# The first two weight units of a twin transformer block side by side, and its first norm by a split sum with Ln and Exp

**Trace summary.** How to read it: one execution, slowest core, us unless ns; L and a number is a source line. 1 busy time by engine, 2 the same in 40 slices (tenths; PEclk the granted TensorE clock), 3 DMA queues, 4 the chain that set the end, 5 groups by cost and what they waited for, 6 DMA issues and landing times. The chain is left out here.

```text
span 2077.2 us, 26460 instructions
## 1 busy us (share of the span) xinstructions
PE 2069.9 (100%) x9514; PEld 1680.8 (81%) x9514; DVE 784.6 (38%) x1290; ACT 774.3 (37%) x1062; POOL 852.6 (41%) x360
## 2 busy tenths in 40 slices
PE   9999999999999999999999999999999999999999
PEld 7888888777777888888888888888878878888887
DVE  5222211666873432222215322211588863222200
ACT  5222323344444442223323332232677754222221
POOL 2444445333322444444454444454322344444543
PEclk9999999999999999999999999999999999999999
DMA  5233233422221232332232323333344432333332
GB/s 175 92 101 101 92 111 101 143 83 63 71 71 60 93 102 91 101 101 94 98 116 91 98 90 100 101 103 110 103 134 130 125 104 91 100 101 98 105 106 77
DMA packets 64383, 209.11 MB, mean 101 GB/s; under 512 B 7936, under 2 KB 8960, under 8 KB 64320
## 3 DMA queue, kind: packets, MB, share of 16 engines
q1 hardware_dynamic: 62912, 205.49, 30.9%
q10 hardware_dynamic: 1408, 2.78, 0.4%
HBM read 193.69 MB, written 2.10 MB: 94 GB/s over the span
## 5 line engine op out<-in xcount | busy, mean ns | idle before, releaser
L431 POOL TENSOR_TENSOR w_lo<-raw,w_hi 128x1024 fp32r<-128x1024 f32 x356 | 852.4, 2408 | 1205.8 <-ACT w_hi L941 1041.6
L474 PE MATMUL ps<-xn_hi,w_hi 128*128 128x512 f32 x1912 | 752.4, 393 | 1.8 <-DVE xn_lo L1315 1.6
L476 PE MATMUL ps<-xn_hi,w_lo 128*128 128x512 f32 x1912 | 745.0, 390 | 0.0
L475 PE MATMUL ps<-xn_lo,w_hi 128*128 128x512 f32 x1912 | 745.0, 390 | 0.0
L474 PEld LDWEIGHTS ps<-xn_hi,w_hi 128*128 128x128 f32 x1912 | 359.2, 188 | 81.2 <-issue 6.1
L476 PEld LDWEIGHTS ps<-xn_hi,w_lo 128*128 128x128 f32 x1912 | 359.3, 188 | 75.7
L941 ACT ACTIVATE w_hi<-raw 128x1024 fp32r<-128x1024 f32 (+1 forms) x362 | 366.7, 1044 | 141.5 <-PE ps L476 131.5
L475 PEld LDWEIGHTS ps<-xn_lo,w_hi 128*128 128x128 f32 x1912 | 359.5, 188 | 72.7 <-issue 0.5
L1276 DVE TENSOR_TENSOR scratch<-ps,rstd 128x512 f32<-128x512 f32 x200 | 137.8, 690 | 576.9 <-PE ps L476 576.5
L475 PE MATMUL ps<-h_lo,w_hi 128*128 128x512 f32 x704 | 273.9, 389 | 0.0
L474 PE MATMUL ps<-h_hi,w_hi 128*128 128x512 f32 x704 | 273.9, 389 | 0.0
(11 more groups left out here) (201 smaller groups left out, 1405.7 us busy)
## 6 DMA issues: line engine op xcount, KB each, us to landing
raw<-weights SPq DMA_DIRECT2D x358, 512.0 KB, 3.4
k_hi_twice<-sb_k_hi SPq DMA_DIRECT2D x31, 128.0 KB, 2.3
k_lo_twice<-sb_k_lo SPq DMA_DIRECT2D x31, 128.0 KB, 2.3
x_sb<-x_t SPq DMA_DIRECT2D x8, 256.0 KB, 5.8
bias<-rel ACTq DMA_DIRECT2D x1, 2048.0 KB, 8.8
q_both<-sb_q_hi SPq DMA_DIRECT2D x16, 128.0 KB, 2.2
q_both<-sb_q_lo SPq DMA_DIRECT2D x16, 128.0 KB, 2.3
out_t<-x_sb SPq DMA_DIRECT2D x7, 256.0 KB, 4.4
```

What stands on the lines that cost most here:

```text
L431: nc.gpsimd.tensor_tensor(w_lo[s][:, :, :], raw[s][:, :, :], w_hi[s][:, :, :].bitcast(F32), ALU.subtract).then_inc(S["lo_done"], 1)
L474: pe.matmul(to, w_hi[s][:, k, :], hi, start=opens, stop=False)
L475: pe.matmul(to, w_hi[s][:, k, :], lo, start=False, stop=False)
L476: last = pe.matmul(to, w_lo[s][:, k, :], hi, start=False, stop=ends)
```

**Starting point.**

| what | value |
|---|---|
| median of 3 executions | 2078.49 us (2077.95 to 2079.7) |
| profiled execution, its own time | 2078.99 us |
| its span | 2077.2 us |
| TensorE busy | 2069.9 us, 9514 matmuls |
| DVE, ScalarE, POOL busy | 784.6, 774.3 and 852.6 us |
| mean granted clock of TensorE | 0.999 of full speed |

**Computes.**

```python
def _rmsnorm(x, g):
    xf = x.astype(jnp.float32)
    y = xf * lax.rsqrt(jnp.mean(xf * xf, axis=-1, keepdims=True) + EPS)
    return (y * g.astype(jnp.float32)).astype(x.dtype)

def _swiglu(x, w_in, w_out):
    gate, up = jnp.split(x @ w_in, 2, axis=-1)
    return (jax.nn.silu(gate) * up) @ w_out
...
x = x + 0.5 * _swiglu(_rmsnorm(x, n1_g[l]), ffn1_w_in[l], ffn1_w_out[l])
```

**Change tried.**

- The loads are reordered: first half of unit 0, x0, first half of unit 1, x1 to x3, second halves of units 0 and 1, x4 to x7, then unit 2 and the rest as before. ScalarE's rounding and DVE's remainders follow that order.
- TensorE runs units 0 and 1 side by side: three matmuls of unit 0 and three of unit 1 for each tile of x, each with waits of its own for w_hi, xn_hi, w_lo and xn_lo.
- Two matmuls on zeros fewer.
- The remainder of unit 3 goes from DVE to POOL, which therefore starts after three counts of lo_done. ScalarE rounds unit 3 between the fourth and the fifth square, no longer after all squares.
- The first norm uses the split sum, with the mean before the third tile of unit 3, and Ln and Exp in place of root and reciprocal.
- In the loop TensorE waits for up_scaled in place of h_made.

```diff
-WARM = 12
+WARM = 10
...
-SUMS = {S_FFN1: 1, S_MIX1: 2, S_FINAL: 3, S_MIX2: 5}
+SUMS = {S_START: 1, S_FFN1: 2, S_MIX1: 3, S_FINAL: 4, S_MIX2: 6}
...
+        load_half(0, False)
+        load_x(0)
+        load_half(1, False)
+        for k in range(1, UK // 2):
+            load_x(k)
+        load_half(0, True)
+        load_half(1, True)
+        for k in range(UK // 2, DT):
+            load_x(k)
         load(2, 2)
...
-        pool.wait_ge(S["lo_done"], NSLOT)
+        pool.wait_ge(S["lo_done"], NSLOT - 1)
+        rest(0, NSLOT - 1)
...
+        def first_two():
+
+            for k in range(DT):
+                hi, lo = xn[k]
+                for u in range(2):
+                    if k == 0:
+                        pe.wait_ge(S["half_hi_done"], u + 1)
+                    elif k == UK // 2:
+                        pe.wait_ge(S["lo_done"], u + 1)
+                    pe.wait_ge(S["xn_hi_done"], k + 1)
+                    pe.matmul(PS[:, u, :], w_hi[u][:, k, :], hi, start=(k == 0), stop=False)
+                    if k == 0:
+                        pe.wait_ge(S["half_lo_done"], u + 1)
+                    pe.matmul(PS[:, u, :], w_lo[u][:, k, :], hi, start=False, stop=False)
+                    pe.wait_ge(S["xn_lo_done"], k + 1)
+                    last = pe.matmul(PS[:, u, :], w_hi[u][:, k, :], lo, start=False, stop=(k == DT - 1))
+                    if k == DT - 1:
+                        last.then_inc(S["unit_done"], 1)
...
             def first_mean(k):
-                if k == 4:
-                    pe.wait_ge(S["consts_in"], 16)
+                if k == 2:
                     mean_square(S_START)
...
-                unit(0, 0, [0] * UK, xn, first_unit_waits(FFN_INPUT[n], FFN_STAT[n]), half=True)
-                unit(1, 1, [1] * UK, xn, half=True)
-            tile(1, 1, first_mean if n == 0 else None)
+                first_two()
+                unit(2, 2, [2] * UK, xn)
+                unit(3, 3, [3] * UK, xn, first_mean)
...
-                    pe.wait_ge(S["h_made"], 2 * it + (FT * n + j - 1))
+                    pe.wait_ge(S["up_scaled"], 2 * it + (FT * n + j - 1))
...
         def root_mean_square(stat):
             act.wait_ge(S["ms_done"], stat + 1)
-            if stat == S_FFN3:
+            if stat in (S_START, S_FFN3):
...
                     else:
-                        ahead(u + 1)
                         ahead(u + 2)
+                        round_sums(S_START)
                     root_mean_square(FFN_STAT[n])
...
         for k in range(DT):
+            if k == UK // 2:
+                round_half(0, True)
+                round_half(1, True)
             act.wait_ge(x_landed[k], 16)
             round_input(k, T_START)
             if k == 0:
-                round_half(0, True)
-        round_half(1, False)
-        round_half(1, True)
+                round_half(1, False)
+        round_weights(2, 2, 0)
         for k in range(DT):
-            if k == 3:
-                round_weights(2, 2, 0)
+            if k == 4:
+                round_weights(3, 3, 0)
             first_square(k)
...
+            elif n == 0:
+                dve.wait_ge(S["rstd_ready"], S_START + 1)
             else:
                 reciprocal_rms(FFN_STAT[n])
...
         for k in range(DT):
+            if k == UK // 2:
+                half_rest(0, True)
+                half_rest(1, True)
             split_input(k, T_START)
             if k == 0:
-                half_rest(0, True)
-        half_rest(1, False)
-        half_rest(1, True)
+                half_rest(1, False)
+        first_rest(2)
         for k in range(DT):
-            if k == 3:
-                first_rest(2)
             add_square(k, first_squares[:, k, :], S_START)
-        first_rest(3)
+        dve.wait_ge(S["consts_in"], 16)
+        nc.vector.tensor_copy(mean_all_r[:, :], mean_all).then_inc(S["mean_r_made"], 1)
+        dve.wait_ge(S["ssq_done"], DT)
+        split_sums(S_START)
```

More of the change, by code:

```diff
@@ L347, in load_next, with load_half, load_x @@
             load(NSLOT * turn + s, s)
[L350 to L358, removed]
-            sp.dma_start(X[:, k, :], x[:, k, :]).then_inc(x_landed[k], 16)
-        load_halves(1, False)
+        def load_half(u, second):
+            half, landed = (slice(UK // 2, UK), raw_landed[u]) if second else (slice(0, UK // 2), S[f"half_landed_{u}"])
+            sp.dma_start(raw[u][:, half, :], weights[u, :, half, :]).then_inc(landed, 16)
+        def load_x(k):
+            sp.dma_start(X[:, k, :], x[:, k, :]).then_inc(x_landed[k], 16)
+        load_half(0, False)
[7 more added lines that the diff above has]
+            load_x(k)
         load(2, 2)
@@ L455, in _, with unit @@
     def _(pe):
-        def unit(u, s, outs, tiles, before=None, start=True, stop=True, part=None, half=False):
+        def unit(u, s, outs, tiles, before=None, start=True, stop=True, part=None):
             k0, k1 = part or (0, len(tiles))
-            if k0 == 0 and half:
-                pe.wait_ge(S["half_lo_done"], u + 1)
-            elif k0 == 0:
+            if k0 == 0:
                 pe.wait_ge(S["lo_done"], u + 1)
             for k in range(k0, k1):
-                if half and k == UK // 2:
-                    pe.wait_ge(S["lo_done"], u + 1)
                 hi, lo = tiles[k]
@@ L497, in before @@
             def before(k):
-                if k == mean_at(stat) and stat != S_START:
+                if k == mean_at(stat):
                     mean_square(stat)
@@ L536, in ffn_up @@
                 first_tile()
+                tile(1, 1)
             else:
-                unit(0, 0, [0] * UK, xn, first_unit_waits(FFN_INPUT[n], FFN_STAT[n]), half=True)
-                unit(1, 1, [1] * UK, xn, half=True)
-            tile(1, 1, first_mean if n == 0 else None)
+                first_two()
+                unit(2, 2, [2] * UK, xn)
+                unit(3, 3, [3] * UK, xn, first_mean)
             with pe.Fori(1, FT // 2) as it:
                 for j in range(2):
-                    pe.wait_ge(S["h_made"], 2 * it + (FT * n + j - 1))
+                    pe.wait_ge(S["up_scaled"], 2 * it + (FT * n + j - 1))
                     tile(2 * it + j, j)
@@ L1735, in _ @@
         for k in range(DT):
+            if k == UK // 2:
+                half_rest(0, True)
+                half_rest(1, True)
             split_input(k, T_START)
             if k == 0:
-                half_rest(0, True)
-        half_rest(1, False)
-        half_rest(1, True)
+                half_rest(1, False)
+        first_rest(2)
         for k in range(DT):
-            if k == 3:
-                first_rest(2)
             add_square(k, first_squares[:, k, :], S_START)
-        first_rest(3)
+        dve.wait_ge(S["consts_in"], 16)
+        nc.vector.tensor_copy(mean_all_r[:, :], mean_all).then_inc(S["mean_r_made"], 1)
+        dve.wait_ge(S["ssq_done"], DT)
+        split_sums(S_START)
         dve.wait_ge(S["to_round_in"], 16)
         nc.vector.tensor_copy(mean_head_r[:, :], to_round[:, :])
-        dve.wait_ge(S["consts_in"], 16)
-        nc.vector.tensor_copy(mean_all_r[:, :], mean_all).then_inc(S["mean_r_made"], 1)
         dve.wait_ge(S["head_gains_in"], 16)
```

**Estimate beforehand.** The prediction took TensorE as the bound, busy 2069.9 of 2077.2 us. Unit 4 starting later, +1.3, and a low clock stretch, +1.5, sum to +2.8 on the median 2078.49: 2081.3, range 2077.2 to 2082.4.

**Effect.** New time over old: 1.0013, so close to no change.

The changed kernel takes 2080.94 us (median of 22 executions) against 2078.51 for the kernel before (22 executions beside them); one disturbed execution of the 22 is left out of the comparison. The ratio is 1.0013, 95% interval 1.0007 to 1.0019: 2.4 us slower, a small loss that is clear of the noise, though it is under the 0.2% that I had taken as the least that can be told. I had forecast 2081.3 and a range from 2077.2 to 2082.4.

What follows compares the result with a forecast made beforehand.

Steps and rivals of the forecast that it cites:

- The step that decided, POOL among the additions: First norm's eight additions on DVE: two POOL subtractions fall among them and block DVE, 2.04 us each.
- The sign that I had named: In the profile after, two additions of DVE take 2.7 us instead of 0.69.
- The end of the additions: DVE's eight additions for the first norm end at 27.3 us with both POOL subtractions among them.
- The first two units: Start on TensorE: units 0 and 1 end at 17.6 or 19.1 instead of 20.48, a gain of 1.4 to 2.9 us.
- From the last addition to the mean and on: First norm: the mean follows 1.53 us after the last addition, and the matmul stream goes on 0.70 later.
- The wait in front of the mean: TensorE in unit 3: the start's gain and 0.46 saved on the mean become a wait of 2.9 to 4.4 us.
- The clock behind it: After TensorE's wait for the mean: another low clock stretch, +1.5 us, chance 0.50; rival, the clock holds, 2079.8, 0.22.
- a second low stretch: Start: one more loss, this or up_scaled late by a long load, +4.4 or more, 2082.9; chance 0.06.
- Unit 4: Its start on TensorE: 33.6 us, 1.3 later than now, or up to 35.2 with a low clock stretch.
- The table load: ScalarE, Ln and Exp: one more load costs 0 to 1.28 us, making up ready at 33.5, still covered by 0.1.
- The matmuls on zeros and the wait for up_scaled: Start and loop on TensorE: two fewer warm matmuls priced at nothing; waiting for up_scaled costs nothing, gives 1.4 us of cover.
- The rival on the other side: POOL costs DVE nothing: additions end at 23.2, unit 4 at 29.6 or 30.5, time 2075.8 to 2076.7; chance 0.13.

Runs made afterwards that it cites:

- the run with twelve: Twelve matmuls on zeros instead of ten, on the changed kernel with unit 3's remainder back on DVE and the Ln/Exp table loaded ahead: 2076.28 us beside 2076.43.
- The first run: The changed kernel with POOL's subtraction for unit 4 held back until the eight additions are done: 2080.62 us.
- the order's part alone: Kernel before with reordered loads, units 0 and 1 side by side, ten matmuls on zeros, up_scaled wait; old norm, unit 3's remainder on DVE behind the additions: 2078.54 us.

**Why the prediction was right, point by point.**

- **The step that decided, POOL among the additions, held in kind and size.** I had 2.04 for each subtraction. Measured: 10.30 with two, 8.28 and 8.29 with one, 6.26 with none, so 2.0 each. The sign that I had named is there too: a longest addition of 2.72.
- **The end of the additions was mis-placed by 1.4:** 25.89 for 27.3. The cost of the block was right and its start was late. The transfers landed sooner than in the trace of before: ScalarE rounded x7 by 12.87 for my 14.2, and unit 2, which the first addition stands behind, was issued at 6.57 for my 7.08 and its rounding began at 13.36 for my 14.6. Of the 1.4, 0.5 is the earlier issue and 0.7 the landing, 6.8 us later for my 7.5. (For x7 I had used some 7 us, after the row for transfers of 512 KB; it is one of 256 KB, whose row in the same view says 5.4.) The landing varies from execution to execution: in the ten experiments with this order of the start the additions began between 15.91 and 17.06, in the middle 16.3, where I had 17.0. This execution, at 15.59, was the earliest of all.
- **The first two units:** 17.49 for the 17.6 that I gave for a full clock, though the first tile started at 6.00 for 5.4. The low stretch of before's start didn't come.
- **From the last addition to the mean and on:** 1.61 for 1.53, then 0.54 for 0.70.
- **The wait in front of the mean:** 3.05, within 2.9 to 4.4. But 2.9 belonged to a start with a low stretch; for the full clock that the start had, I had said 4.4, and the early additions took 1.35 off it.
- **The clock behind it:** a low stretch, 1.64 for 1.5 in the profiled execution. The weighing against a full clock (0.50 to 0.22) was fair as well: 17 of 21 executions had one or two. But a second low stretch, which I had put among the losses at 0.06 and at 2082.9 or more, came in eight of them, at 2082.32.
- **Unit 4:** 33.76. With the low stretch that this execution had, my place was 35.1, so it came 1.3 early, and that is the additions' 1.4. Of the two terms of my sum the clock's came in full (1.64 for 1.5), and the one for the wait, +1.3, was here -0.15 (33.76 - 1.64 against 32.27). In the run with matmuls on zeros, where the additions began at 16.18 and the clock was full, it was +0.64 (32.91).
- **The table load:** one more came, and was covered. It took 1.28, and Exp began 0.01 behind it (28.94 and 30.23), so no drain shows here either. Up was scaled at 32.19, 1.57 before unit 4.
- **The sum:** the span grew by 1.6 where I had 2.8, but the median by 2.4. What made up for it is the term on which I spent one sentence, the distance between the profiled execution and the median. Before, the profiled one had a low stretch and most had none, so the median lay 0.5 under it; after, the profiled one had one and eight of 21 had two, and the median lay 0.4 above it. I had carried the 0.5 over unchanged. Two errors, additions placed too late and that distance, nearly cancel, so that the total came out within 0.4 is luck; the mechanism is not.
- **The matmuls on zeros and the wait for up_scaled** were priced at nothing. For the first, the run with twelve agrees. That h_made would have held unit 4 up was not tried. The traces bear on it: in the changed kernel h of the first tile was made at 33.53, 0.23 before unit 4; without a subtraction in the chain it was made at 30.90, when unit 4 had been running since 29.70.

The rival on the other side, that POOL costs DVE nothing, described a kernel that can be had: with the sum in PSUM it took 2076.01, and the rival's time was 2075.8 to 2076.7.

**What to carry to other kernels.**

When work is handed from DVE to POOL, list what DVE does in that stretch with two operands in SBUF: each of those operations can be stopped until POOL's instruction is through, here for 2.0 us by each subtraction of 128 x 1024 that got in first (1.7 where DVE came 0.5 us behind POOL). Either keep POOL out until the whole chain is through, the split sum included, or put one of the two operands into PSUM, which here left both engines at full speed. And where a change makes the busiest engine early, look at once for the next thing that it will wait for: here one chain of additions cost a wait of 3 us, and the idle stretch on TensorE then cost a second time through its clock.

**What the runs showed of the hardware that I had not expected.**

- The number of low stretches of the clock differs from execution to execution of one and the same kernel: 0, 1 or 2 in the changed kernel, at 2079.94, 2080.82 and 2082.32. A single profile tells one of these. The first run, with a wait of 3.21, had one in eight of 11 executions, and none in the profiled one. A shorter wait (1.26 in front of the mean) brought none in 11 executions, and one of 2.88 (the order's part alone) was beside three executions of 11 with a low stretch. The side-by-side start by itself brings none either: in the seven runs that have it and no wait for the sum over 1.3 us (the one with matmuls on zeros among them), all 77 executions kept the full clock, where the kernel before had a low stretch in 21 of 93. Where the second low stretch of the eight executions lies is open, since none of them was profiled.
- With 14 matmuls on zeros in the wait of 3 us the full clock held in all 11 executions.
- Whoever of DVE and POOL comes first holds the other: at 23.37 POOL came 0.14 after DVE's split sum and took 2.80; at 24.86 it came 0.51 ahead of it, and DVE took 2.38 for 0.69.
